# Fourier layer of a two-layer backbone: output products of TensorE placed between the spreads of late modulation, two tiles ended between VectorE's sums

**Trace summary.** How to read it: one execution, slowest core, us unless ns; L and a number is a source line. 1 busy time by engine, 2 the same in 40 slices (tenths; PEclk the granted TensorE clock), 3 DMA queues, 4 the chain that set the end, 5 groups by cost and what they waited for, 6 DMA issues and landing times. The chain is left out here.

```text
span 3963.4 us, 36791 instructions
## 1 busy us (share of the span) xinstructions
PE 3440.3 (87%) x9512; PEld 1678.9 (42%) x9512; DVE 2693.8 (68%) x6302; ACT 1638.8 (41%) x4790; POOL 1452.8 (37%) x1321
## 2 busy tenths in 40 slices
PE   8888888888988989999999889888888888888886
PEld 4433433334444444455554474343333333333332
DVE  5767667768988977555554477547767777767765
ACT  3124444444555544533333305414444444444443
POOL 0024344444444444444443200024444444444342
PEclk9999999999999999999999898999999999999999
DMA  7379999999999999999999850149999999999997
GB/s 304 138 302 419 420 420 411 420 420 396 415 403 393 417 419 418 408 420 419 419 418 420 352 205 0 75 197 420 419 420 415 417 416 414 403 420 417 414 409 324
DMA packets 202627, 1462.16 MB, mean 369 GB/s; under 512 B 23088, under 2 KB 23472, under 8 KB 27056
## 3 DMA queue, kind: packets, MB, share of 16 engines
q0 software_dynamic: 189648, 1375.82, 84.4%
q1 hardware_dynamic: 12768, 84.00, 5.3%
HBM read 1457.63 MB, written 2.10 MB: 368 GB/s over the span
## 5 line engine op out<-in xcount | busy, mean ns | idle before, releaser
L1289 PE MATMUL ps<-arena 128*128 128x512 f32 x5120 | 2423.9, 613 | 423.3 <-ACT arena L1330 420.4
L1436 POOL DMA_INDIRECT arena<-experts,arena x1280 | 1432.9, 1119 | 2061.4 <-PE ps L1289 1787.8
L1361 DVE CUSTOM_DVE_ANT_0 arena<-arena 128x1024 f32<-128x1024 f32 x1280 | 1559.6, 1225 | 872.0 <-DMA arena<-experts,arena 862.9
L1289 PEld LDWEIGHTS ps<-arena 128*128 128x128 f32 x5120 | 929.2, 192 | 1739.7 <-ACT arena L1330 871.2
L1322 ACT ACTIVATE arena<-arena 128x1 f32<-128x1 f32 x1280 | 258.2, 202 | 1556.4 <-DVE arena L1361 1546.4
L1330 ACT ACTIVATE arena<-arena 128x128 f32<-128x128 f32 x1280 | 513.9, 402 | 94.3 <-issue 4.4
L1326 ACT ACTIVATE arena<-arena 128x1 f32<-128x1 f32 x1280 | 377.0, 295 | 89.9 <-issue 2.4
L1112 PE MATMUL ps<-arena 128*128 128x256 f32 x1280 | 289.5, 379 | 1.1 <-ACT arena L1258 1.1
L1112 PEld LDWEIGHTS ps<-arena 128*128 128x128 f32 x1280 | 242.0, 190 | 61.4 <-issue 31.1
L662 PE MATMUL ps<-arena 128*128 128x256 f32 x1024 | 239.2, 389 | 4.1 <-ACT arena L644 4.1
L662 PEld LDWEIGHTS ps<-arena 128*128 128x128 f32 x1024 | 200.6, 197 | 55.7 <-issue 25.3
(11 more groups left out here) (172 smaller groups left out, 2008.0 us busy)
## 6 DMA issues: line engine op xcount, KB each, us to landing
arena<-diff_w_in SPq DMA_DIRECT2D x24, 1024.0 KB, 9.0
arena<-experts,arena POOLq DMA_INDIRECT x1280
arena<-w_mod SPq DMA_DIRECT2D x16, 1024.0 KB, 4.9
arena<-w_late POOLq DMA_DIRECT2D x16, 1024.0 KB, 5.5
arena<-peer_wq SPq DMA_DIRECT2D x12, 1024.0 KB, 8.3
arena<-w_mod SPq DMA_DIRECT2D x4, 2048.0 KB, 17.9
arena<-w_early SPq DMA_DIRECT2D x8, 1024.0 KB, 9.3
arena<-b_mod POOLq DMA_DIRECT2D x12, 512.0 KB, 10.1
```

The lines of the kernel that those rows point to most:

```text
L1289: last = nc.tensor.matmul(acc(t)[:, half * 512:(half + 1) * 512], diag[:, n % DIAGS, :], ring[:, n % SLOTS, D + half * 512:D + (half + 1) ...
L1361: nc.vector.tensor_tensor_reduce(out=u_row, in0=u_row, in1=h_of(t), scale=1.0, scalar=0.0, op0=ALU.mult, op1=ALU.add, accum_out=dots[:, j: ...
L1436: nc.gpsimd.indirect_dma_start(out=ring[:, n % SLOTS, :], out_offset=None, in_=experts, in_offset=bass.IndirectOffsetOnAxis(ap=idx_sb[:, u ...
```

**Timings so far.**

- time, median of 3 runs: 3962.28 us (3957.52 to 3963.97)
- profiled execution: its own time: 3965.18 us
- profiled execution: span: 3963.4 us
- TensorE (PE) busy: 3440.3 us, 87%
- VectorE (DVE) busy: 2693.8 us, 68%
- ScalarE (ACT) busy: 1638.8 us, 41%
- GpSimd (POOL) busy: 1452.8 us, 37%
- mean granted TensorE clock: 0.973 of full speed
- DMA over the span: 1462.16 MB, mean 369 GB/s

**Computes.**

```python
mod_l = (silu(c) @ w_mod[i] + b_mod[i])          # 6 x 1024 numbers for the latent tokens
mod_c = (silu(c_ctx) @ w_mod[i] + b_mod[i])      # and 6 x 1024 for the context
hl = modulate(rmsnorm(xl, norm_g[i, 0]), sh1_l, sc1_l)
f = fft2(hg, axes=(1, 3), norm='ortho').real     # hg: h in 8 groups of 128 columns
y = f.reshape(B, L, D_MODEL) @ w_out             # the output product
xl = xl + ga1_l * yl
h = modulate(rmsnorm(xl, norm_g[i, 1]), sh2_l, sc2_l)
...
q = (h @ w_q)                                    # PEER: 8 heads, two halves of a key
s = einsum('thcd,hcnd->thcn', q, keys)
sv, si = top_k(s, 16)                            # 16 best of each half, then of their pairs
...
act = gelu(einsum('tkd,td->tk', u[eb], hb))
out = einsum('tk,tkd->td', gb * act, v[eb])
```

**Change tried.** On TensorE output products 0, 1, 2 and 3 come ahead of spread 3, spread 4, spread 5 and the turning of the first tile, one ahead of each, and product 4 stands behind spread 6 ahead of the second query product. On VectorE tiles 0 and 1 are ended inside the loop of late sums (behind the second half of chunks 4 and 5), tiles 2 and 3 between the later sums, and the first routing follows the addition of chunk 6; the second routing precedes the end of tile 5. ScalarE writes the squares of the first normed tile, which nobody reads, to another place. (`LATE` is 8, `NT` is 6.)

```diff
@@ fourier_dve
             if j >= 1:
                 late_out(dve, 0, j - 1)
             late_sum(dve, 0, 2 * j + 1)
+            if j >= LATE - 4:
+                dve.drain()
+                fourier_finish(dve, j - (LATE - 4))
         late_out(dve, 0, LATE - 3)
@@ norm_act
-            nc.scalar.activation(h_of(t), X[:, order[t], :], ACT.Square, accum_out=s1)
+            nc.scalar.activation(at(PHT_AT, D) if t == 0 else h_of(t), X[:, order[t], :], ACT.Square, accum_out=s1)
@@ TensorE
                     fourier_pe(pe)
+                    fourier_out(pe, 0)
                     late_spread(pe, 0, 3)
-                    fourier_out(pe, 0)
+                    fourier_out(pe, 1)
                     late_spread(pe, 0, 4)
+                    fourier_out(pe, 2)
                     late_spread(pe, 0, 5)
-                    fourier_out(pe, 1)
+                    fourier_out(pe, 3)
                     turn_h(pe, 0)
-                    fourier_out(pe, 2)
                     q_product(pe, 0)
                     q_turn(pe, 0)
                     W(pe, "keys", 16)
                     key_product(pe, 0)
-                    fourier_out(pe, 3)
                     late_spread(pe, 0, 6)
+                    fourier_out(pe, 4)
                     q_product(pe, 1)
                     q_turn(pe, 1)
                     key_product(pe, 1)
-                    fourier_out(pe, 4)
                     late_spread(pe, 0, 7)
                     fourier_out(pe, 5)
@@ VectorE
                     fourier_dve(dve)
-                    fourier_finish(dve, 0)
                     norm_dve(dve, 0)
                     late_sum(dve, 0, 12)
+                    fourier_finish(dve, 2)
                     late_sum(dve, 0, 13)
-                    fourier_finish(dve, 1)
-                    fourier_finish(dve, 2)
-                    route_first(dve, 0)
                     fourier_finish(dve, 3)
                     late_out(dve, 0, 6)
+                    route_first(dve, 0)
                     late_sum(dve, 0, 14)
                     late_sum(dve, 0, 15)
                     fourier_finish(dve, 4)
                     late_out(dve, 0, 7)
                     dve.drain()
+                    route_first(dve, 1)
                     fourier_finish(dve, 5)
-                    route_first(dve, 1)
```

**Estimate beforehand.** The stream of gathered expert rows, starting after TensorE's sixth output product, was taken to bound the kernel. The opening's terms put the first gather at 222.7 us against 231.16, 8.4 less, giving 3953.9 us, between 3949 and 3958.

**After the run.** Run time stayed within half a per cent, down by 0.25%.

The kernel after takes 3955.31 us (median of 13 runs, 3942.91 to 3959.44); the kernel before, in the same 13 rounds, 3963.97 us (3957.52 to 3970.65). The ratio is 0.9975 with a 95% interval from 0.9968 to 0.9982: faster by 0.25% (0.18 to 0.32%); the medians alone differ by 8.7 us, 0.22%.

A forecast was written before the change was run, and what follows sets the result against it.

The forecast's parts named there:

- The bound: Gathered expert rows, about 420 GB/s, start after TensorE's sixth output product; the change is worth what it moves this start.
- The sum: TensorE's opening, step by step from the last channel transform: first gather at 222.7 us against 231.16, 8.4 us less.
- the slow spread after a gap: Spread 7 on TensorE, after waiting for the last two late sums: 3.4 us.
- products 3 and 4: Two output products on TensorE, said to fill times in which TensorE idled or VectorE waited.
- 7 us of lost VectorE time early on: VectorE waits for the spreads in the opening: 7 us lost, set against the times that two products fill.
- The rival, VectorE ready sooner: Experiments' rival: the gain is VectorE being ready for expert rows sooner; the swap alone gives about 3957 us; no chance given.
- The danger that was named: TensorE's clock stays low after the gap ahead of spread 7: gathers 5.5 us later than before, 3967.8 us.
- within 0.2%: Outcome for the whole kernel: a change inside the bound of 0.2%, called nearly as likely as "faster".

**Why the prediction was right, and where its reading was loose.**

The kernel became 8.7 us faster by the medians (ratio 0.9975, 0.9968 to 0.9982) because the first gather of the first layer, which waits for TensorE's sixth output product, comes 8.4 us sooner after the last channel transform (114.95 us instead of 123.34). TensorE's list in the opening has the same work and shorter gaps: it idled 7.9 us in that stretch instead of 15.2. In one pair of traces that transform itself began 2.6 us earlier after the change (105.23 against 107.82 us). A second trace of the kernel before has it at 105.07, so the change is not needed for that; whether it makes the early start more frequent, eight traces do not tell.

**The bound was right.** The prediction said that the change is worth what it moves the first gather, and that the shift passes to the end. With the matmuls of the last output product run twice, the first gather came 13.75 us later and the kernel took 13.9 us more by the medians (3969.23 against 3955.31, from different rounds). From the first gather to the last expert product of the first layer it then took 2012.2 us, against 2012.9 in the kernel after; that the two agree within a microsecond shows the passing for the first layer, and for the rest only the medians do.

**The sum was right.** Counted from the start of the last channel transform, it gave 64.1 us to the turning of the first tile, 66.4 to the query product, 85.1 to the end of the first routing, 96.6 to the end of the last late sum, 100.1 to the last output product and 114.9 to the first gather; the trace shows 63.9, 66.0, 85.2, 96.7, 100.2 and 115.0. (Its terms as printed do not add up to the tenth: 111.8 with four times 13.7 and three times 1.7 is 171.7, not 171.9. That is rounding and changes nothing.) It worked because each engine was followed in its program order with the waits between them, and nearly all durations had been seen before: also the slow spread after a gap (3.4 us forecast, 3.61 measured) against 1.88 without.

**What pays.** Before, TensorE waited 13.2 us for VectorE's sums, ahead of spreads 3 and 5; products 0 and 2 now stand in these places, with product 1 between them. New gaps came to 6.0 us (0.95 ahead of the first product, 1.10 for the copy of the turned tile, 3.90 ahead of spread 7), so idle time fell by 7.3 us. One spread instead of two ran at the low clock, worth 1.5 us (3.55 and 3.40 us before, 3.61 and 1.88 after), and 0.2 us went to a slower first output product and first query product (14.00 and 3.72 us instead of 13.90 and 3.62). The prediction named products 3 and 4 as the ones that fill idle times, which was loose. By place, products 0 and 2 fill the two gaps. By count, one product more, the fourth (product 3), is done ahead of the query product, which still begins 66.0 us after the last channel transform, where it had been 66.6; what product 4 fills, no run shows by itself. But product 3 has to move with the others: with it alone put back behind the first key product, TensorE idled 5.67 us ahead of the turning, the first gather came 9.7 us later, and the kernel took 3967.0 us (1.0003 of before, 0.9994 to 1.0012). How much hangs on VectorE's new order of sums and tile ends, or on the other place for ScalarE's squares, was not measured alone.

**What it costs was right in kind.** The prediction counted 7 us of lost VectorE time early on; VectorE waited 8.1 us more for spreads (14.1 against 6.0) and 22.9 us less for output products (2.3 against 25.2). The loss cost nothing that shows, since TensorE was the busy engine in that stretch: ahead of the first routing VectorE still waited 0.89 us for spread 6.

**The rival, VectorE ready sooner, is worth nothing that shows.** VectorE's first expert product moved from 243.34 to 225.83 us, 17.5 us where the first gather moved 11.0 (by the same two traces), but it then waits for rows. With the second routing put back behind the end of tile 5, VectorE began at 232.20 us and had caught up by its ninth product (249.49 against 249.54); the kernel took 3954.49 us (0.9974 of before, 0.9964 to 0.9984), all of the gain. The exchange alone, on the kernel before, gave 0.9992 (0.9983 to 1.0001).

**The danger that was named did not come.** The last product was to take twice its time if TensorE's clock stayed low after the gap ahead of spread 7. Windows of the kernel after, in the order length, PE, PEld, DVE, ACT, POOL busy, granted clock, DMA share, GB/s:

```profile
202.00:205.40 3.40, 3.40 (x4) 1.50 (x5) 2.45 (x2) 0.00 (x0) 0.00 (x0) 0.51 0.00 0
205.50:219.30 13.80, 13.80 (x33) 5.83 (x31) 10.09 (x39) 1.59 (x3) 0.00 (x0) 1.00 0.58 228
```

The spread after 3.90 us of idling ran at the lower level (0.51 of 2.4 GHz, 3.61 us), and the product behind it at the full one (13.90 us). The Trainium skill, "TensorE: Matmul & The Clock Gate", section "What's actually happening", says the same: the throttled clock is the default, and activity releases it. The Trainium skill, "Perfetto Trace Analysis", section "Optimization Strategies", advises, where TensorE idles for other engines, to work on those that block it; here the 13.2 us of waiting for sums fell to 3.9 without making VectorE's sums any faster, by putting other TensorE work in front of the wait.

**How near the bound.** By 8.4 us the forecast lay at 0.21%, and the prediction held "within 0.2%" nearly as likely as "faster"; the measured 0.25% has 0.18 to 0.32 around it, so the hesitation was fair. That the medians differ by just 8.7 us is partly luck: the medians of the kernel before, in two sets of rounds, were 3963.97 and 3965.95 us.

**To carry to other kernels.**

Where two engines take turns in an opening and a DMA-bound stream starts behind them, look for the engine whose list is nearly without gaps and for what ends its gaps; work of that engine that depends on nothing late goes in front of its waits, even if the other engine then waits more. A later consumer of the stream that gets ready sooner is worth nothing as long as it waits for rows anyway. Compare two traces from the last event ahead of the change: here 2.6 of the 11.0 us between two first gathers arose ahead of it.

**What was not expected of the hardware.**

The Fourier stage ahead of the change took two lengths in executions of the same code: in the kernel before the last channel transform began at 107.82 us once and at 105.07 another time. TensorE was busy for 12.69 us of the stretch from 46.5 to 62 us in both, but the mean granted clock there was 0.67 in the first case and 0.89 in the second, so more matmuls at 1.2 GHz (0.5 of the full 2.4 GHz) account for the difference: 12.69 times 0.22 is 2.8 us of work at the full clock. The Trainium skill, "TensorE: Matmul & The Clock Gate", section "What's actually happening", says that the window in which the clock gate looks at TensorE's activity runs freely and does not start anew with a kernel. These two traces, with 0.67 and 0.89 for the same code, fit that, though they do not show the cause.

The attention stage also varies: from VectorE's last expert product of the first layer to its sixth of the second, eight traces show 404.4 to 410.4 us, with no plain relation to when the first layer's gathers began. That scatter of 6.0 us is about two thirds of the effect, so one execution of each kernel does not decide: those of the kernel before took from 3957.52 to 3970.65 us.
